# Attention in rounds of two heads, with the heads' matmuls alternating on TensorE

**Profiler page.** The page is one execution under the profiler, slowest core; times in us unless marked ns, Lnnn a source line. Parts: engine busy times, 40 slices in busy tenths (PEclk is TensorE's granted clock), DMA queues, the critical chain, the costliest instruction groups (busy, mean ns, idle before and its releaser), DMA issues.

```text
span 1617.6 us, 29936 instructions
## 1 busy us (share of the span) xinstructions
PE 1560.5 (96%) x11028; PEld 1227.5 (76%) x11028; DVE 1259.4 (78%) x1528; ACT 1054.0 (65%) x1424; POOL 0.2 (0%) x4
## 2 busy tenths in 40 slices
PE   6998979999999899999999999999999999999996
PEld 6878879999989777677777777777777777777774
DVE  6875456555557755999889889889889889889885
ACT  5764345434445247778778778778778778777774
POOL 0000000000000000000000000000000000000000
PEclk9999999999999999999999999999999999999998
DMA  8003024554543132999999999999999999999993
GB/s 352 3 1 121 4 80 157 195 184 169 191 158 144 52 117 80 353 366 377 357 369 367 359 369 363 364 367 361 366 373 353 374 368 353 375 367 359 367 372 113
DMA packets 100923, 425.42 MB, mean 263 GB/s; under 512 B 8160, under 2 KB 8160, under 8 KB 95344
## 3 DMA queue, kind: packets, MB, share of 16 engines
q1 hardware_dynamic: 100848, 424.38, 70.1%
HBM read 423.30 MB, written 1.05 MB: 262 GB/s over the span
## 4 chain that ended last, share of the span: by engine, by line
PE 61%; DVE 1%; ACT 1%; issue 0%; DVEq 0%; ACTq 0%
PE bank L158 20%; PE bank L156 19%; PE bank L157 19%; PE bank L1926 1%; PE bank L1946 1%; PE bank L1876 1%; DVE w_low L153 1%; ACT w_high L150 0%; PE bank L2201 0%; ACT xn L2228 0%; DVE x_tok_low L2090 0%; ACT scratch L2230 0%; DVE xn L2179 0%; ACT xT L2053 0%; DVE bank L2167 0%
## 5 line engine op out<-in xcount | busy, mean ns | idle before, releaser
L153 DVE TENSOR_TENSOR w_low<-ring,w_high 128x1024 fp32r<-128x1024 f32 x801 | 932.2, 1217 | 45.5 <-ACT w_high L150 45.3
L150 ACT ACTIVATE w_high<-ring 128x1024 fp32r<-128x1024 f32 x801 | 799.9, 1049 | 74.9 <-PE bank L158 54.9
L156 PE MATMUL bank<-w_high,slots_high 128*96 128x512 f32 x448 | 179.6, 401 | 0.0
L156 PE MATMUL bank<-w_high,more_slots_high 128*96 128x512 f32 x448 | 179.5, 401 | 0.0
L156 PE MATMUL bank<-w_high,turned_high 128*96 128x512 f32 x448 | 175.0, 391 | 2.1 <-DVE turned_low L153 1.8
L158 PE MATMUL bank<-w_high,slots_low 128*96 128x512 f32 x448 | 176.8, 395 | 0.0
L158 PE MATMUL bank<-w_high,more_slots_low 128*96 128x512 f32 x448 | 176.8, 395 | 0.0
L158 PE MATMUL bank<-w_high,turned_low 128*96 128x512 f32 x448 | 176.6, 394 | 0.0
L157 PE MATMUL bank<-w_low,turned_high 128*96 128x512 f32 x448 | 175.9, 393 | 0.0
L157 PE MATMUL bank<-w_low,slots_high 128*96 128x512 f32 x448 | 175.4, 391 | 0.0
L157 PE MATMUL bank<-w_low,more_slots_high 128*96 128x512 f32 x448 | 175.4, 391 | 0.0
(11 more groups left out here) (351 smaller groups left out, 2412.0 us busy)
## 6 DMA issues: line engine op xcount, KB each, us to landing
ring<-in_w_moe SPq DMA_DIRECT2D x224, 1024.0 KB, 6.5
ring<-in_w_moe SPq DMA_DIRECT2D x224, 512.0 KB, 5.9
ring<-in_w_ffn SPq DMA_DIRECT2D x22, 1536.0 KB, 6.4
ring<-in_w_in SPq DMA_DIRECT2D x15, 1536.0 KB, 6.6
ring<-in_w_out SPq DMA_DIRECT2D x6, 1536.0 KB, 7.1
scratch<-in_x SPq DMA_DIRECT2D x2, 512.0 KB, 4.0
out_y<-xn SPq DMA_DIRECT2D x4, 256.0 KB, 2.9
const<-in_const SPq DMA_DIRECT2D x1, 948.0 KB, 13.2
```

The costliest lines, as they stand in the source:

```text
L150: return nc.scalar.activation(dst, src, ACT.Copy)
L153: return nc.vector.tensor_tensor(dst, src, high.bitcast(f32), sub)
L156: nc.tensor.matmul(out, left[0], right[0], start=start, stop=False, **flags)
```

**Timings so far.**

- time, median of 3 runs: 1623.22 us (1623.17 to 1623.41)
- profiled execution: 1619.44 us, its span 1617.6 us
- granted TensorE clock, mean: 0.992 of full speed
- busy, share of the span: PE 96%, VectorE 78%, ScalarE 65%
- scores (L440), 32 instructions: 7.9 us busy, first at 68.7 us, last at 108.3 us
- weigh (L460), 32 instructions: 8.6 us busy, first at 82.9 us, last at 118.1 us
- turn (L450), 32 instructions: 5.2 us busy
- key sums (L469): 98.36 us to 100.24 us

**Task.**

```python
p = rms_norm(x, norm1) @ w_in
y_a = rwkv7_mixer(p[..., :RW_IN], ...)
y_b = gqa_axial_attention(p[..., RW_IN:], q_norm, k_norm)
x = x + concatenate([y_a, y_b]) @ w_out
...
# gqa_axial_attention: 8 query heads x 64, 2 key/value heads x 64, per-head RMS norm, rotary positions
s = einsum('bkgqd,bskd->bkgqs', q_blk, k)
pr = softmax(s, axis=-1)
o = einsum('bkgqs,bskd->bqkgd', pr, v)
```

**Patch.** Scores are issued for a pair of heads at once, in the order query block 0 of both heads, then query block 1 of both; weighted values likewise, token half 0 of both heads and then token half 1. A pair's scores wait for the exponentials of both heads of the pair before, its weighted values for both copies. On TensorE the turns of a pair now stand together, ahead of the next pair's scores. No instruction of ScalarE or VectorE moves.

```diff
-            def scores(u):
-                i, h = u // 2, u % 2
-                if u >= 2:
-                    pe.wait_ge(exp_ready, 2 * (u - 1))
+            def scores(i):
+                if i:
+                    pe.wait_ge(exp_ready, 4 * i)
                 for q in range(2):
-                    last = nc.tensor.matmul(ps[4 + u % 2][:, q * S:(q + 1) * S], rope[HD * h:HD * (h + 1), i, q * P:(q + 1) * P],
-                                            rope[HD * h:HD * (h + 1), 4], start=True, stop=True)
-                last.then_inc(scores_ready, 1)
+                    for h in range(2):
+                        last = nc.tensor.matmul(ps[4 + h][:, q * S:(q + 1) * S], rope[HD * h:HD * (h + 1), i, q * P:(q + 1) * P],
+                                                rope[HD * h:HD * (h + 1), 4], start=True, stop=True)
+                        if q:
+                            last.then_inc(scores_ready, 1)
...
-            def weigh(u):
-                i, h = u // 2, u % 2
-                pe.wait_ge(turned_copied, u + 1)
-                if i and h == 0:
+            def weigh(i):
+                pe.wait_ge(turned_copied, 2 * i + 2)
+                if i:
                     pe.wait_ge(heads_copied, i)
                 for t in range(TT):
-                    last = nc.tensor.matmul(ps[7][HD * h:HD * (h + 1), 0:S], v_tok[:, t, HD * h:HD * (h + 1)],
-                                            probs_t[:, u % 2, t], start=(t == 0), stop=(t == TT - 1))
-                last.then_inc(heads_ready, 1)
+                    for h in range(2):
+                        last = nc.tensor.matmul(ps[7][HD * h:HD * (h + 1), 0:S], v_tok[:, t, HD * h:HD * (h + 1)],
+                                                probs_t[:, h, t], start=(t == 0), stop=(t == TT - 1))
+                        if t:
+                            last.then_inc(heads_ready, 1)
...
             scores(0)
-            scores(1)
             project(12)
             project(13)
             pe.wait_ge(v_tok_ready, 1)
             turn(0)
-            scores(2)
             turn(1)
-            scores(3)
+            scores(1)
             project(14)
             weigh(0)
             project(15)
+            turn(2)
+            turn(3)
+            scores(2)
+            project(16)
             weigh(1)
-            turn(2)
-            scores(4)
-            project(16)
-            weigh(2)
-            turn(3)
-            scores(5)
             project(17)
             key_sums()
-            weigh(3)
             turn(4)
-            scores(6)
+            turn(5)
+            scores(3)
             project(18)
-            weigh(4)
-            turn(5)
-            scores(7)
+            weigh(2)
             project(19)
-            weigh(5)
             turn(6)
             gate_up_product()
-            weigh(6)
             turn(7)
-            weigh(7)
+            weigh(3)
```

**Effect.** The edit cost 0.67% of the run time.

The changed kernel took 1632.87 us (median of 4 runs, 1631.27 to 1633.46), the kernel before 1623.2 us (4 runs, 1620.0 to 1623.41). The ratio is 1.0067, 95% interval 1.0053 to 1.0081: slower, by about 11 us by the ratio and 9.7 us between the two medians.

The account below looks back on a forecast made before the run. The prediction took ScalarE's and VectorE's fixed order as the bound, the stage ending through VectorE. Waits for copies delay the key product, so about 7.7 us, with some latency 8, reach the end: 1631.2 us, range 1627.5 to 1635.5.

Parts of the forecast that it names:

- a round of two heads would cost about 1.25 us: Paired scores or weighted values on TensorE: a round estimated at 1.25 us, about 0.9 us saved each time.
- the second round would delay the key sums by some 4.3 us: Round two's second turn waits for ScalarE's copy; the copy at 94.77 moves to about 98.0, key sums some 4.3 us late.
- head 6's maximum would then wait for the turn of head 5 behind the key norm: Head 5's turn waits for a copy behind the key norm; VectorE takes head 6's maximum near 111.9 instead of 103.45 us.
- about 7.7 us would reach the recurrence: VectorE from the key product (near 112.8 instead of 105.15 us) to the recurrence: almost unbroken, so about 7.7 us reach the end.
- The way to the other side: Copies come early enough to hide the waits, about four paired rounds save 0.9 us each: 1619.6 us; chance of faster 0.05.

**Why the prediction was right, and which term was too small.**

It was right in direction and mechanism, and near in size: 1631.2 us were forecast, 1632.87 us measured, with a ratio to the kernel before of 1.0067 (95% interval 1.0053 to 1.0081). Against the kernel before that is 8 us forecast, and 9.7 us between the medians or 10.9 us by the ratio measured. That it came so near is in part luck: the waits were put somewhat too long and the half clock behind them was left out, and the two errors have opposite signs.

The main cause is the order of the calls, not the alternation. In the changed kernel the turn of a pair's second head (the transposes of its probabilities) stands directly behind that of the first and needs ScalarE's copy of it, which ScalarE makes only when it has done its earlier work. TensorE waited 1.96, 2.68 and 5.07 us there (before the change 0.89 us for head 1 and nothing for heads 3 and 5), and 1.93 us more for the copies of the second pair; the recurrence's first products started 10.2 us later for it. With the heads still alternating and only those turns and two pairs' weighted values moved behind scores, projection tiles or the key sums, the kernel took 0.9974 of the time before (95% interval 0.9962 to 0.9985), 4.2 us less than before. With the order kept and the alternation undone it stayed at 1.0061.

Point by point:

- That a round of two heads would cost about 1.25 us and save about 0.9 us held, and was a little cautious: 1.13 us at full clock, as long as one head alone took. The Trainium skill's page "TensorEngine Tiling (Array Packing)", section "Tiling Modes", says that different tiles of the array can load weights and multiply in parallel; the trace agrees, with 8 instructions on two halves of the rows in 1.13 us where 4 on one half took the same. The reason that I gave for it, the alternation, was not needed: with one head's matmuls issued after the other's, a round took 1.14 us too, and so did the first two heads of the kernel before, which it already issued one behind the other (8 instructions in 1.14 us).
- That the second round would delay the key sums by some 4.3 us was too little: they ended 5.6 us late (107.16 against 100.24 us, less 1.28 us by which this execution was late from its start). With idle matmuls in the waits, which kept the clock at 1.00, they ended 3.8 us late (104.37 us, less 0.3 us of a late start), so the path was right and the clock was left out.
- That head 6's maximum would then wait for the turn of head 5 behind the key norm held in kind: VectorE stood idle for 5.52 us before it, and took it 11.1 us late (without the late start) where 8.5 us were forecast. With the second round's order mended alone the kernel was still 3.2 us slower than before, with VectorE idle there for the same 5.52 us.
- That about 7.7 us would reach the recurrence was the mis-sized term: its first products started 10.2 us late. With the waits filled they started 7.0 us late (126.21 against 118.88 us, less 0.3 us). The 3.2 us between the two are TensorE's half clock behind its waits: three rounds of scores of 2.0 to 2.1 us instead of 1.13, and a turn of 1.09 instead of 0.63 us, which add up to 3.2 us. The forecast took all durations at full clock, though it had itself forecast the waits; its sum at full clock was 0.7 us too long.
- The way to the other side, that the copies come early enough and four paired rounds save 0.9 us each, failed only on the copies. Where they were in time, with the turns moved apart, the kernel did gain 4.2 us; the trace has the key sums end at 95.98 us instead of 100.24 us. The 1619.6 us of that sentence were 3.6 us below the time before. How much of the gain is the pairing's and how much the new order's was not separated.

What stays open: 1.8 us of the 13.3 us between the two profiled spans arise behind the recurrence's start. With the same order of calls and the heads in turn, where the first products start as late, only 0.4 us arise there, so most of the 1.8 us may be a difference between executions.

**What to carry to other kernels.**

When steps of two work items are brought together on one engine, write down for each what it needs from the other engines and where those engines, which keep their order, make it; a pair that shares one buffer (here the bank of the turned probabilities) needs other work between its two uses, as long as the copy takes to come. Pairing for the overlap and pairing everything else are separate decisions: here the scores and weighted values gained by standing side by side, and the turns lost by it. A wait that is put into TensorE may cost more than its own length: here TensorE ran at half clock behind three of the four waits for copies, which added 3.2 us.

**What the runs showed of the hardware.**

- Float32 matmuls of two heads on different halves of the array's rows overlapped fully when they only followed each other: 8 instructions of 256 columns in 1.14 us, one head after the other or alternating, and 4 instructions of one head in 1.13 us. The same holds for the weighted values, which use different halves of the columns (8 instructions in 1.08 us alternating, 1.09 us in turn, 4 in 1.08 us).
- TensorE's granted clock stood at 1.00 while it waited 1.96 us, and at 0.51 in the 3 us behind that, although it was busy all through them; the same behind waits of 2.68 us (0.50) and 5.07 us (0.50). Behind the wait of 1.93 us for the second pair's copies it was 1.00 (101 to 105 us), and behind one of 0.90 us with the turns apart 1.00, so the length of the last wait alone does not tell. The Trainium skill's page "TensorE: Matmul & The Clock Gate", section "What's actually happening", says that the throttled state is the default and that activity releases it. The trace agrees: idle matmuls in the waits, whose results nobody reads, kept it at 1.00 from 75 to 124 us.
- At half clock a round of two heads' scores took 2.0 to 2.1 us where it took 1.13 us at full clock, and a turn 1.09 us instead of 0.63.
